# A depthwise convolution's taps on TensorE as three fp32r products, with 12 more taps moved there from VectorE

## The diff under test

A tap on TensorE becomes three fp32r products (high by high, high by low, low by high) of a tap's high and low part with the data's high and low part. ScalarE writes the high parts (`tap_highs`, `share_highs`), GpSimd the low parts (`tap_lows`, `share_lows`) and the diagonals, four in one operation of 512 columns. Batches of four taps take the place of five or six, and the second half's batches now stand between the first four IN2A blocks. Twelve of the 31 taps of VectorE's last group of the first half (group 7) go to TensorE in three batches behind GATEA blocks 0, 1 and 3, into bank 5; VectorE adds that partial sum at the end. The diff, cut to its core (semaphores and helper views are left out):

```diff
-TAP_BATCH = (0, 6, 11, 16, 21, 26, TAPS)
+TAP_BATCH = (*range(0, TAPS, 4), TAPS)
+NBATCH = len(TAP_BATCH) - 1
+SHARED, SHARED_TAPS = (7, 0), 12
...
+        TAP2 = at("TAP2", [P, TAPS, 2], o_small, F32R)
...
+        YGR = at("YGR", [P, KD, S], area + 33728, F32R)
+        DIAG = at("DIAG", [P, KD, S // P, P], area + 33728, F32R)
+        EDGE = HALF // 2 + TAPS - 1
+        SHARE2 = YGR[:, 4, HALF + EDGE + 2:HALF + EDGE + 2 + 2 * SHARED_TAPS]\
+            .rearrange("p (t e) -> p t e", e=2)
...
+            def tap_lows(n):
+                c, h = TAP_GROUPS[n]
+                if n == 0:
+                    pool.wait_ge(tap_hi, 1)
+                    g.tensor_tensor(TAP2[:, :, 1], TAPW[:, c, :], TAP2[:, :, 0].bitcast(F32), ALU.subtract)\
+                        .then_inc(tap_lo, 1)
+                    pool.wait_ge(tap_lo, 1)
+                for side in range(2):
+                    first = h * HALF + side * HALF // 2
+                    pool.wait_ge(tap_hi, 2 + 2 * n + side)
+                    g.tensor_tensor(tap_part(1, side), G1[:, c, first:first + EDGE], tap_part(0, side).bitcast(F32),
+                                    ALU.subtract).then_inc(tap_lo, 1)
             def diagonals(b):
-                if b == 0:
-                    pool.wait_ge(taps_in, 16)
-                    pool.wait_ge(h_new[0], KD)
-                if b == 6:
-                    pool.wait_ge(h_new[0], 2 * KD)
+                n, part = divmod(b, NBATCH)
+                h = TAP_GROUPS[n][1]
                 if b >= 2:
                     pool.wait_ge(taps_run, b - 1)
-                (c, h), part = TAP_GROUPS[b // 6], b % 6
-                for i in range(TAP_BATCH[part], TAP_BATCH[part + 1]):
-                    j = taps_of(h)[i]
-                    g.tensor_scalar(diagonal(b, i - TAP_BATCH[part]), IDENT[:], TAPW[:, c, j:j + 1], None, ALU.mult)\
-                        .then_inc(diag_ready, 1)
+                for i in range(TAP_BATCH[part], TAP_BATCH[part + 1], 2):
+                    j, taps = taps_of(h)[i], min(2, TAPS - i)
+                    row = 2 * (b % 2) + (i - TAP_BATCH[part]) // 2
+                    pairs = TAP2[:, j:j + taps, :].rearrange("p t e -> p (t e)").bitcast(F32)
+                    g.tensor_tensor(DIAG[:, row, 0:2 * taps, :],
+                                    IDENT[:].unsqueeze(1).broadcast_to((P, 2 * taps, P)),
+                                    pairs.unsqueeze(2).broadcast_to((P, 2 * taps, P)), ALU.mult).then_inc(diag_ready, 1)
+            def share_lows():
+                c, h = SHARED
+                j = taps_of(h)[0]
+                pool.wait_ge(share_hi, 1)
+                g.tensor_tensor(SHARE2[:, :, 1], TAPW[:, c, j:j + SHARED_TAPS], SHARE2[:, :, 0].bitcast(F32),
+                                ALU.subtract).then_inc(share_lo, 1)
+                for side in range(2):
+                    first = h * HALF + side * HALF // 2
+                    pool.wait_ge(share_hi, 2 + side)
+                    g.tensor_tensor(share_part(1, side), G1[:, c, first:first + EDGE], share_part(0, side).bitcast(F32),
+                                    ALU.subtract).then_inc(share_lo, 1)
+                pool.wait_ge(share_lo, 3)
+            def share_diagonals(b):
+                if b >= 2:
+                    pool.wait_ge(share_run, b - 1)
+                for i in range(0, 4, 2):
+                    pairs = SHARE2[:, 4 * b + i:4 * b + i + 2, :].bitcast(F32).rearrange("p t e -> p (t e)")
+                    g.tensor_tensor(DIAG[:, 2 * (b % 2) + i // 2, 4:8, :], IDENT[:].unsqueeze(1).broadcast_to((P, 4, P)),
+                                    pairs.unsqueeze(2).broadcast_to((P, 4, P)), ALU.mult).then_inc(share_diag, 1)
...
-            BUILT = {P_IN1A + 4: (0,), P_IN1A + 6: (1,), P_IN1A + 11: (2,), P_IN1A + 13: (3,), P_IN1A + 15: (4,),
-                     P_IN1B + 1: (5,), P_GATEB + 6: (6, 7), P_IN2A + 2: range(8, 12)}
+            BUILT = {P_IN1A + 9: (0,), P_IN1A + 11: (1,), P_IN1A + 13: (2,), P_IN1A + 15: (3,), P_IN1B + 1: (4,),
+                     P_IN1B + 3: (5,), P_IN1B + 5: (6,), P_IN1B + 7: (7,), P_GATEB + 6: (8,), P_GATEB + 7: (9,),
+                     P_IN2A + 2: (10, 11), P_IN2A + 3: (12, 13), P_IN2A + 4: (14, 15)}
+            LOWS = {P_IN1A + 8: 0, P_GATEB + 5: 1}
...
+                if p == P_IN1B + 8:
+                    share_lows()
+                    share_diagonals(0)
+                if p == P_IN1B + 9:
+                    share_diagonals(1)
+                if p == P_GATEA + 1:
+                    share_diagonals(2)
+                if p in LOWS:
+                    tap_lows(LOWS[p])
                 for b in BUILT.get(p, ()):
...
-                n, part = divmod(b, 6)
+                n, part = divmod(b, NBATCH)
                 c, h = TAP_GROUPS[n]
+                acc = bank((6, 5)[n]).rearrange("p (s t) -> p s t", s=2)
                 if part == 0:
                     pe.wait_ge(x_split, (X_IN1[1], X_IN2[0])[h] + KD)
-                    wait_freed(pe, (N_A, c, h))
-                    if n >= 1:
-                        pe.wait_ge(group_ready, n)
-                pe.wait_ge(diag_ready, TAPS * n + TAP_BATCH[part + 1])
+                    pe.wait_ge(tap_lo, 3 + 2 * n)
+                pe.wait_ge(diag_ready, (TAPS + 1) // 2 * n + (TAP_BATCH[part + 1] + 1) // 2)
                 for i in range(TAP_BATCH[part], TAP_BATCH[part + 1]):
                     j = taps_of(h)[i]
-                    m = nc.tensor.matmul(bank(6), diagonal(b, i - TAP_BATCH[part]),
-                                         G1[:, c, h * HALF + j:(h + 1) * HALF + j], start=i == 0, stop=i == TAPS - 1,
-                                         skip_group_check=True)
+                    for t, (ed, ev) in enumerate(((0, 0), (0, 1), (1, 0))):
+                        m = nc.tensor.matmul(acc, diagonal(b, i - TAP_BATCH[part], ed),
+                                             YGR[:, 4 + 2 * ev:6 + 2 * ev, j:j + HALF // 2], start=i == 0 and t == 0,
+                                             stop=i == TAPS - 1 and t == 2, skip_group_check=True)
                 m.then_inc(taps_run, 1)
+            def share_taps(b):
+                c, h = SHARED
+                acc = bank(5).rearrange("p (s t) -> p s t", s=2)
+                if b == 0:
+                    pe.wait_ge(x_split, X_IN1[1] + KD)
+                    pe.wait_ge(h_new[1], KD)
+                    pe.wait_ge(share_lo, 3)
+                pe.wait_ge(share_diag, 2 * (b + 1))
+                for i in range(4):
+                    j = taps_of(h)[4 * b + i]
+                    for t, (ed, ev) in enumerate(((0, 0), (0, 1), (1, 0))):
+                        m = nc.tensor.matmul(acc, DIAG[:, 2 * (b % 2) + i // 2, 4 + 2 * (i % 2) + ed, :],
+                                             YGR[:, 4 + 2 * ev:6 + 2 * ev, HALF + j:HALF + j + HALF // 2],
+                                             start=b == 0 and i == 0 and t == 0,
+                                             stop=b == SHARED_TAPS // 4 - 1 and i == 3 and t == 2, skip_group_check=True)
+                m.then_inc(share_run, 1)
...
-                    if i >= 8 and i % 2 == 0:
-                        run_taps((i - 8) // 2)
+                    if i >= 10 and i % 2 == 0:
+                        run_taps((i - 10) // 2)
                 for i in range(10):
                     half_job(P_IN1B + i, ((N_B, N_A)[i % 2], GLU_ORDER[i // 2], 1), X_IN1[1] if i == 0 else None)
-                    if i in (0, 2):
-                        run_taps(4 + i // 2)
+                    if i % 2 == 0:
+                        run_taps(3 + i // 2)
                 for k in range(KD):
                     half_job(P_GATEA + k, (N_G, k, 0))
+                    if k in (0, 1, 3):
+                        share_taps((0, 1, 3).index(k))
+                pe.wait_ge(cf_ready[0], CONV_GROUPS[0].index(SHARED[0]) + 1)
...
-                for b in range(6, 12):
-                    run_taps(b)
                 pe.wait_ge(m_split, 1)
-                pe.wait_ge(group_ready, 2)
+                pe.wait_ge(group_ready, 1)
+                pe.wait_ge(x_split, X_IN2[0] + KD)
                 for c in range(8):
                     hooks = ((1, lambda: half_sum(1, H_LN)), (5, lambda: half_wide(1, H_LN))) if c == 7 else ()
                     front_job(P_IN2A + c, (IN2, c, 0), (IN2, c - 2, 0) if c >= 2 else None,
                               X_IN2[0] if c == 0 else None, hooks)
+                    if c < 4:
+                        run_taps(NBATCH + 2 * c)
+                        run_taps(NBATCH + 2 * c + 1)
                     if c == 4:
+                        pe.wait_ge(group_ready, 2)
...
+            def tap_highs(n):
+                c, h = TAP_GROUPS[n]
+                if n == 0:
+                    nc.scalar.activation(TAP2[:, :, 0], TAPW[:, c, :], ACT.Copy).then_inc(tap_hi, 1)
+                act.wait_ge(h_new[0], KD * (n + 1))
+                wait_freed(act, (N_A, c, h))
```

(58 more changed lines are left out.)

## The program it belongs to

```python
def odd_mixer(h, w_in, dw_w, dw_b, ln_g, ln_b, w_out):
    proj = h @ w_in
    a, b, gate = jnp.split(proj, [CONV_WIDTH, 2 * CONV_WIDTH], axis=-1)
    glu = a * jax.nn.sigmoid(b)
    conv = lax.conv_general_dilated(          # 31 causal taps for each channel
        glu, dw_w.astype(glu.dtype), window_strides=(1,), padding=[(CONV_K - 1, 0)],
        dimension_numbers=('NWC', 'WIO', 'NWC'), feature_group_count=CONV_WIDTH)
    cf = conv.astype(jnp.float32) + dw_b.astype(jnp.float32)
    mu = jnp.mean(cf, axis=-1, keepdims=True)
    var = jnp.mean(jnp.square(cf - mu), axis=-1, keepdims=True)
    cn = (cf - mu) * lax.rsqrt(var + EPS) * ln_g.astype(jnp.float32) + ln_b.astype(jnp.float32)
    y = jax.nn.silu(cn).astype(h.dtype) * jax.nn.silu(gate)
    return y @ w_out
```

## Baseline

| | |
|---|---|
| time, median of 3 runs (lowest to highest) | 2202.93 us (2198.22 to 2207.03) |
| the profiled execution's own time, its span | 2204.82 us, 2203.0 us |
| busy in the span: TensorE, VectorE, ScalarE, GpSimd | 97%, 51%, 23%, 35% |
| VectorE tap `L2108`, x348 | 262.7 us busy, 755 ns each |
| GpSimd `WL` subtraction `L694`, 1024 columns, x207 | 2425 ns each |
| GpSimd addition `L749`, 512 columns, x58 | 1291 ns each |
| GpSimd diagonal `L738`, 128 columns, x62 | 594 ns each |
| busy from 480 to 640 us, of 160 us: TensorE, VectorE, GpSimd | 160.0, 150.2, 118.1 us |
| busy from 640 to 720 us, of 80 us: TensorE, VectorE | 74.7, 71.8 us |
| TensorE's first sum over channels (`L1044`) | first starts at 635.7 us |
| VectorE: first `mids` of the first half, last tap of the second half | 648.96 us, 846.7 us |

### Profiler output for the unedited kernel

One profiled execution on the slowest core, in us unless ns is written; L12 is line 12 of the kernel. 1 busy time (PEld: TensorE's weight loads), 2 busy tenths in 40 slices (PEclk: granted clock), 3 DMA queues, 4 the chain that ended last, 5 costly groups with the idle time before them and its releaser, 6 DMA issues.

```text
span 2203.0 us, 24066 instructions
## 1 busy us (share of the span) xinstructions
PE 2128.3 (97%) x9720; PEld 1675.2 (76%) x9720; DVE 1116.0 (51%) x1463; ACT 506.0 (23%) x832; POOL 760.3 (35%) x606
## 2 busy tenths in 40 slices
PE   7999999999999998989998999999999999999997
PEld 6887877777777767778886556777888888888886
DVE  6137563779999888151563676352322323313223
ACT  3002553421224413220111554111110100101102
POOL 3221015567767853434243000222222222222220
PEclk9999999999999998999999999999999999999999
DMA  4432017444544523447225442222222222222222
GB/s 178 138 116 72 25 60 246 172 153 143 176 160 154 171 96 115 157 151 246 77 79 142 90 92 78 101 96 77 96 96 96 96 96 96 96 96 96 96 96 105
DMA packets 71086, 259.85 MB, mean 118 GB/s; under 512 B 8961, under 2 KB 9217, under 8 KB 70209
## 3 DMA queue, kind: packets, MB, share of 16 engines
q1 hardware_dynamic: 40064, 148.69, 21.6%
q0 software_dynamic: 29808, 108.54, 13.7%
q10 hardware_dynamic: 1104, 1.10, 0.2%
HBM read 230.80 MB, written 12.65 MB: 111 GB/s over the span
## 4 chain that ended last, share of the span: by engine, by line
PE 59%; issue 28%; POOL 8%; DVE 4%; ACT 1%; DMA 1%; POOLq 0%; DVEq 0%; ACTq 0%
PE PS L808 55%; POOL WL L694 6%; DVE PS L2108 3%; PE PS L1062 2%; POOL WH L687 1%; DMA WH<-weights 1%; DVE OT L2511 0%; PE PS L917 0%; PE PS L1271 0%; PE PS L909 0%; ACT SQH L1533 0%; ACT PS L1618 0%; PE PS L1160 0%; DVE PS L2141 0%; ACT VX L1723 0%
## 5 line engine op out<-in xcount | busy, mean ns | idle before, releaser
L808 PE MATMUL PS<-XHM,WH 128*128 128x512 f32 (+1 forms) x1976 | 690.2, 391 | 24.9 <-DVE XLM L1884 12.3
L808 PE MATMUL PS<-XLM,WH 128*128 128x512 f32 (+1 forms) x1976 | 674.0, 382 | 0.0
L808 PE MATMUL PS<-XHM,WL 128*128 128x512 f32 (+1 forms) x1976 | 670.6, 381 | 0.0
L687 POOL DMA_DIRECT2D WH<-weights x207 | 119.2, 576 | 1323.7 <-PE PS L808 1305.5
L694 POOL TENSOR_TENSOR WL<-WRAW,WH 128x1024 fp32r<-128x1024 f32 x207 | 502.0, 2425 | 28.7 <-DMA WH<-weights 24.3
L808 PEld LDWEIGHTS PS<-XHM,WH 128*128 128x128 f32 x1976 | 368.5, 190 | 117.7 <-issue 22.9
L808 PEld LDWEIGHTS PS<-XLM,WH 128*128 128x128 f32 x1976 | 376.1, 190 | 79.8 <-issue 3.1
L808 PEld LDWEIGHTS PS<-XHM,WL 128*128 128x128 f32 x1976 | 375.5, 190 | 75.2
L2108 DVE SCALAR_TENSOR_TENSOR PS<-G,TAPW,PS 128x512 f32<-128x512 f32 x348 | 262.7, 755 | 11.7
L2489 DVE TENSOR_TENSOR X<-X,PS 128x1024 f32<-128x1024 f32 x64 | 78.2, 1222 | 243.5 <-PE PS L808 243.5
L2479 DVE SCALAR_TENSOR_TENSOR TM<-PS,RBM 128x1024 f32<-128x1024 f32 x32 | 39.1, 1225 | 246.4 <-PE PS L808 246.4
(11 more groups left out here) (253 smaller groups left out, 2084.8 us busy)
## 6 DMA issues: line engine op xcount, KB each, us to landing
WRAW<-weights SPq DMA_DIRECT2D x207, 512.0 KB, 3.5
WH<-weights POOLq DMA_DIRECT2D x207, 512.0 KB, 4.5
XTOK<-x SPq DMA_DIRECT2D x8, 512.0 KB, 7.6
x_kept<-X SPq DMA_DIRECT2D x4, 1024.0 KB, 7.6
X<-x_kept SPq DMA_DIRECT2D x8, 512.0 KB, 5.1
x_kept<-X SPq DMA_DIRECT2D x8, 512.0 KB, 8.6
X<-x_kept SPq DMA_DIRECT2D x2, 2048.0 KB, 9.6
out<-OT SPq DMA_DIRECT2D x8, 512.0 KB, 2.6
```

The source lines that it names most:

```text
L687: g.dma_start(WH[:, u, :], weights[WORDER[p]]).then_inc(w_hi[u], 16)
L808: m = nc.tensor.matmul(dst[:, a:b], w, v[:, a:b], start=first and n == 0, stop=last and n == 2)
```

## A guess before measuring

TensorE, busy from 480 to 640 us, was taken to set OUT1A's start through the first mean and VectorE's normalisation: 17 us later, less 6 of slack, is 11; the second half returns about 2, so 9 us slower, 2211 us (2197 to 2222).

## Measured

Change in run time: +0.97%.

The changed kernel takes 2225.16 us (median of 5 runs, 2223.08 to 2225.63) against 2202.93 us before (2198.22 to 2207.03): ratio 1.0097, 95% interval 1.0085 to 1.0109, so about 22 us or 1% slower. The profiled execution's span is 2223.5 us, before it was 2203.0 us.

A forecast was written before the change was run, and what follows sets the result against it.

The forecast's parts named there:

- The sign: Whole kernel: 9 us slower, 2211; slower by over 0.5% was given 0.38, faster by over 0.5% 0.13.
- the largest chance, 0.49: Whole kernel: the chance given to a time within 0.5% of the kernel before.
- The main cause: IN1A, GATEA, GATEB: GpSimd, running in order, waits before making the next weight blocks, so TensorE stands for them.
- 4.9, 1.5, 5.6 and 6.5: TensorE's predicted stands in us for weight blocks at IN1A, IN1B, GATEA and GATEB, in that order.
- The taps' own price: TensorE's taps: 0.695 us instead of 0.858 each; 31 per half save 5.0 us, the shared 12 add 8.3 us.
- The slack of 6 us: First mean: VectorE had 6 us of slack, so TensorE's 17 us bring the normalisation only 11 us later.
- 17 us later to the first mean: TensorE up to the first mean: added taps, stands and some reduced clock make it 17 us later.
- The stand at GATEB: Second half: high parts wait for gate 4, evacuated at 763.9, so TensorE stands about 6.5 us.
- gives back about 2 us: Second half: returns about 2 us, as its taps stand between blocks that wait for VectorE anyway.
- The reduced clock: TensorE up to the first mean: "some reduced clock" counted within the 17 us, with no size of its own stated.

## Afterwards

### Why the prediction missed

The forecast was 2211 us with a range to 2222 (its sum, 9 us on 2202.93, gives 2211.9); measured were 2225. The sign and the cause were right, though the largest chance, 0.49, was given to a time within 0.5% of before. The size was wrong. Of the 12 us that the forecast lacked at VectorE's last tap of the second half (21.0 us later in place of 9), 4.5 come from a slack that was counted on and was not there, 1.1 from the way up to the first mean, and 6.4 from the second half, where a stand was booked as hidden and was on the path. The price of the reduced clock was too low as well, but up to the first mean other errors made up for most of that.

**The main cause, as forecast.** The kernel became slower because TensorE stood idle for weight blocks that GpSimd made too late. GpSimd executes one program in order. The change puts waits for ScalarE and TensorE into it ahead of weight blocks that TensorE needs at once. TensorE stood 4.18, 0.47, 5.10 and 6.13 us, 15.9 us in all; the prediction had 4.9, 1.5, 5.6 and 6.5. With these waits and the diagonals behind them alone put one or two weight blocks later, and all the change's work kept, the kernel took 2200.2 us against 2225.16. With three such waits alone put into the kernel before, it took 2217.15 us against 2202.47. The Trainium skill, "Trainium Architecture — The Big Picture", section "Inside one NeuronCore", says that every engine has an instruction stream of its own and that the engines meet only through semaphores. The trace agrees: GpSimd stood 8.93 us for TensorE's shared taps, made its two operations on diagonals in 2.04 us, and only then issued and subtracted the weight block for which TensorE was standing.

**The taps' own price, right.** The prediction said that three fp32r products take 0.695 us in place of 0.858 us for an fp32 tap, so that 31 taps save 5.0 us and 12 more add 8.3 us; measured are 0.703 us, so 4.8 us saved and 8.4 us added. The Trainium skill, "FP8 and Floating Point Precision", section "TensorE Precision Notes", counts four passes for true fp32. An estimate by that count, with one pass for each fp32r product, is that three products save a quarter; here they saved 18%, and the measurement decides.

**The slack of 6 us, wrong: the step that failed.** The prediction let TensorE come 17 us later to the first mean (measured: 18.1) and took 6 us off, because VectorE had started its subtraction of the mean 6.4 us after the mean's end. But the next step on the path is the sum of squares, and that stands in TensorE's program at a fixed place, 84 matmuls and 19.48 us behind the mean. Before, it came 21.0 us behind the mean's end (663.53 less 642.54, which is the mean's start at 635.67 and the 6.87 us that it takes). So the slack there was 1.5 us, and the normalisation came 16.6 us later and not 11. A second run shows the same slack: in the kernel before with three such stands put in, the first mean came 8.2 us later and the sum of squares 6.7.

That the first mean itself came 18.1 us later, close to the 17 of the prediction, is partly luck. The gaps up to it were 2.2 us shorter than predicted (9.8 us in place of 12.0), and what was lost behind them 3.3 us more (5.0 us in place of the 1.7 that are left of the 17).

**The stand at GATEB (the gates of the second half), booked as hidden, wrong.** The prediction said that the second half waits for VectorE anyway and gives back about 2 us in all. VectorE itself waits there for a broadcast that TensorE makes behind the stand: its scaling started 24.6 us later than before, which is the 16.6 us from above, the gap of 6.1 us, and 1.9 us for the lower clock behind it (three matmuls took 1.65 us where they take 0.70, and the broadcast 2.00 where it took 1.08). With the wait at GATEB alone put later, the kernel took 2216.35 us, 8.8 us less. What the second half did give back is the 5.0 us that VectorE used to stand behind TensorE's taps ahead of the next input's blocks. Of that 1.4 us are lost again, 1.22 of them in a wait of VectorE for ScalarE, so that 24.6 becomes 21.0 us at the last tap. With the wait at GATEB put later this loss went too: from the scaling to the last tap it was 75.9 us in that run, 77.2 in the changed kernel.

**The reduced clock, too small.** The prediction had less than 2 us for it up to the first mean. Behind the gaps of 4.18 and 5.10 us the granted clock was 0.55 and 0.50, where it had been 1.00 before, and 72 and 24 matmuls took 18.52 and 8.44 us, 1.8 and 2.9 us more than at the 11.12 us for 48. Behind the gap of 0.47 us the granted clock stayed at 1.00, and the 24 matmuls took 5.83 us, so some 0.3 us behind a gap comes without any fall of the clock. A granted clock of 0.50 is 1.2 GHz of 2.4. The Trainium skill, "TensorE: Matmul & The Clock Gate", section "What's actually happening", has just these two levels, and that idle time takes the engine to the lower; the trace agrees, with 1.00 ahead of the gaps of 5.10 and 6.13 us and 0.50 behind them, and stretches between are mixtures.

**Not forecast, and without effect.** VectorE stood 21.4 us for the shared partial sum. With that addition moved behind the next group of taps, the kernel took 2225.43 us: VectorE stood as long for the first mean instead. The change also brings no clear gain with GpSimd's waits put right: in the run with all of them later the 12 taps taken from VectorE come back as 8.8 us of standing for the partial sum, the first mean is 2.0 us later, and the kernel is about 2 us faster than before (ratio 0.9988), with an interval that reaches 1.0.

### What to carry to other kernels

Before putting a wait into an engine's program, look at what stands behind it in that program: a helper that is 35% busy becomes the bottleneck if weights for TensorE queue behind one wait. Put such a wait behind the preparation of the next blocks, as late as its own consumer allows. And count slack at the next fixed place in the program of the engine that sets the pace, not at the first consumer that happens to wait.

### What the runs showed that was not expected

TensorE's clock was lower behind stands of 3.3 us too: in the kernel before with three such stands, the granted clock over the next 4 us was 0.63, 0.57 and 0.57, and 9.9 us of standing went with 14.7 us of time. And GpSimd multiplies four diagonals of 128 columns in one operation in about 1.0 us (two in 2.04 us), where one alone took 0.594 us: the wide form makes a diagonal for less than half the price. The change needs 148 diagonals in place of 62; with all of them kept and only the place of the waits and diagonals moved, the kernel took 2200.2 us, so their number did not make it slower.
